# Feed-forward stage 1 of a hybrid decoder step on 8 cores: the order of the up products and the down tiles

## Chip, cores and metric

The kernel runs on the 8 cores of one Trainium2 chip; each core computes its own share and the cores do not talk to each other. The metric is the device time of the slowest core in microseconds, the median over runs.

## What is computed

One inference step of a decoder layer: a half-step feed-forward block, a projection with two kinds of attention, a merge, and a second half-step feed-forward block. The change touches only the first feed-forward block:

```python
def _half_ffn(h, g_pre, g_post, w_gate, w_up, w_down):
    u = _rms(h, g_pre)
    f = (jax.nn.silu(u @ w_gate) * (u @ w_up)) @ w_down
    return h + 0.5 * _rms(f, g_post)

hp = _half_ffn(hp, *ffn1)
qa, ka, va, qb, kb, vb, ga, gb = _split_in(_rms(hp, g_mix_pre[layer]), w_in[layer])
...
hp = _merge(hp, oa, ob, ga, gb, *out_w)
hp = _half_ffn(hp, *ffn2)
```

The model width is 1024, the hidden width 2816, the prompt has 512 tokens. In this first block every core computes all 512 columns (N = 512).

## The kernel before, in words

Each engine's program is written out by hand, and semaphores join them. Weights come as chunks of 128 x 2048 f32 (1 MB) in one stream, whose order is the list that `_stream_names()` returns. A chunk `u{j}` holds the gate and up columns of hidden tile j (22 tiles, j = 0 to 21), a chunk `d{b}` the down rows of hidden tiles 2b and 2b+1 (11 chunks). `AT[name]` is the position of a chunk in the stream.

Every f32 product is made of three fp32r products: weight high part x activation high part, high x low and low x high (`product`, L1355 to L1359). So each chunk is split first. SP loads it into one of R = 6 slots of `raw` (`load`). ScalarE writes the high part into one of HL = 3 slots of `w_hi` (`hi(i)`, L611), and GpSimd writes the low part, raw minus high, into `w_lo` in two instructions (`lo(i)`, L529). `hi(i)` may start only when TensorE has finished with chunk i - 3, since both lie in the same slot i % 3; `wait_through` waits for the last result of that chunk. TensorE waits at the head of each chunk until its low part is there (`wait_split`, `wait_low`). ScalarE, GpSimd and SP go through the stream strictly in its order.

The work of the stage:

- `up(j)` on TensorE: two results of 24 matmuls each, u{j}g and u{j}u, in banks 0 and 1 for even j, 2 and 3 for odd j.
- `down(b, t, ...)`: tile t of 8 of the down product, 6 matmuls each, in bank 4 + t % 4. So tile 4 uses the bank of tile 0, and `begin` makes TensorE wait until VectorE has read tile 0 out.
- `gate_up(j)` on VectorE: `gate_part` (L977) takes the gate result out of its bank, ScalarE applies Silu (`silu`, L662), and `up_part` takes the up result (L984), multiplies (L989), makes the high part (L992) and the low part (L994) of the hidden tile.
- `add_down` on VectorE: adds a down tile to the running sum `f` (L1005 for the first block, L1007 after it).

All engines loop over blocks b = 0 to 8 (BLK - 2 = 9 of them). Before, a block of TensorE is up(2b+2), up(2b+3), then the eight down tiles of b, which use hidden tiles 2b and 2b+1 of the block ahead. VectorE does gate_up(2b+2), gate_up(2b+3), then the eight additions. ScalarE walks the stream with `silu` ahead of `hi(i + HL)`. After the nine blocks comes a tail that the change leaves alone: up(20) for the first half of the columns, the eight tiles of d9, up(21) and up(20) for the other halves, d10, and the norm of the result. In the stream the tail is d9, u20, u21, d10.

The order of results within each bank is a list of its own (`_results`), from which the semaphore counts are taken.

Of the kernel before, what the change touches and what calls it, by code (L numbers as in the profile page):

```python
# [29 lines left out]
KD = D // P  # L30
# [7 lines left out]
BLK = KF // 2  # L38
# [32 lines left out]
HL = 3  # L71
# [15 lines left out]
def _stream_names():  # L87
    names = ["u0", "u1"]
    for b in range(BLK - 2):
        names += [f"u{2 * b + 2}", f"u{2 * b + 3}", f"d{b}"]  # L90
    names += [f"d{BLK - 2}", f"u{KF - 2}", f"u{KF - 1}", f"d{BLK - 1}"]
    names += ["kb0", "kb1", "vb0", "qb0", "qb1", "vb1", "ka0", "ka1", "ka2", "va0", "va1", "va2", "qa0", "qa1", "qa2"]
    names += [f"g{c}" for c in range(8)] + ["pa", "pb0", "pb1"] + [f"wo{c}" for c in range(4)]


    for b in range(UPS):
        parts = (2 * b, 2 * b + 1) if b < UPS - 1 else (2 * b,)
        names += [f"G{n}" for n in parts] + [f"V{n}" for n in parts]
        names += [f"D{n}" for n in (2 * b - 2, 2 * b - 1) if n >= 0]
    return names + [f"D{n}" for n in range(2 * (UPS - 1), BLK)]  # L100


STREAM = _stream_names()
AT = {name: n for n, name in enumerate(STREAM)}

# [8 lines left out]
def _results():  # L114
    order = [("sum_x", 7)]

    def up(j):
        return [(f"u{j}g", 2 * (j % 2)), (f"u{j}u", 2 * (j % 2) + 1)]

    order += up(0) + up(1)  # L120
    for b in range(BLK - 2):
        order += up(2 * b + 2) + up(2 * b + 3) + [(f"d{b}_{t}", 4 + t % 4) for t in range(KD)]

    def halves(names, g):
        return [(f"{name}_{g}", b) for name, b in names]


    even, odd = up(KF - 2), up(KF - 1)
    last = [(f"d{BLK - 1}_{t}", 4 + t % 4) for t in range(KD)]
    order += halves(even, 0) + [(f"d{BLK - 2}_{t}", 4 + t % 4) for t in range(KD)] + halves(odd, 0) + halves(even, 1)  # L130
    order += halves(last, 0) + halves(odd, 1) + [("post0", 0)] + halves(last, 1) + [("post1", 1)]
    order += [(f"kb_{t}", t) for t in range(4)] + [("vb0_0", 4), ("pre0", 6), ("pre1", 7), ("vb0_1", 5), ("tok", 6)]
    order += [("qb0", 7), ("qb1", 6), ("qbt0", 0), ("ht_0", 1), ("ht_1", 2), ("vb1_0", 4), ("qbt1", 3)]
    order += [("bs0", 0), ("bs1", 1), ("vb1_1", 5), ("ka0_0", 2), ("ka0_1", 3), ("bt0", 6), ("bs2", 4)]
    order += [("ka1", 7), ("ka2", 0), ("bo0", 1), ("bt1", 6), ("kat1", 2), ("bs3", 5), ("kat2", 3)]
    order += [("va0_0", 4), ("va0_1", 7), ("bo1", 1), ("bt2", 6), ("va1", 0), ("bo2", 1), ("bt3", 6), ("va2", 2)]
    order += [("qa0", 3), ("qa1", 4), ("qat0", 5), ("qa2", 0), ("qat1", 1), ("bo3", 7), ("gate0", 2), ("qat2", 3)]
    order += [("as0_0", 4), ("as0_1", 5), ("as1_0", 6), ("as1_1", 7), ("ss_a", 0), ("ss_b", 3)]
    order += [("gate1", 1), ("at0_0", 4), ("at0_1", 5), ("at1_0", 6), ("at1_1", 7), ("st_a", 0), ("gate2", 2)]
    order += [("ao0", 4), ("ao1", 5), ("st_b", 3), ("gate3", 0), ("so_a", 6), ("so_b", 7)]  # L140
    order += [("pa_0", 2), ("pa_1", 4), ("pb_0", 5), ("pb_1", 3), ("mt_0", 6), ("mt_1", 7), ("wo_0", 0), ("wo_1", 1)]
    order += [("ot_0", 2), ("ot_1", 4)]
    for b in range(UPS):
        order += [(f"Ug{b}", (3, 6)[b % 2])] + [(f"hh{b - 1}", (b - 1) % 2)] * (b > 0) + [(f"Uu{b}", (5, 7)[b % 2])]
    order += [(f"hh{UPS - 1}", (UPS - 1) % 2), ("D_0", 2), ("D_1", 4)]
    used = [0] * 8
    at = {}
    for name, b in order:
        at[name] = (b, used[b])
        used[b] += 1  # L150
    return at


RESULT = _results()


# [27 lines left out]
def step_program(nc, w_stream, x_t, gains_in, b_bias, b_bias_s, ident_in, mask_in, bias_in, s_bias_in, ka_cache,  # L184
# [28 lines left out]
    f = perm("f", [P, KD, N])  # L213
# [102 lines left out]
    with ctx:  # L316
# [43 lines left out]
        def half(g):  # L360
            return slice(g * HALF, (g + 1) * HALF)

        def columns(g):

            return slice(0, N) if g is None else half(g)

        def up_result(j, which, g):
            return f"u{j}{which}" + ("" if g is None else f"_{g}")

        def bank_of(result):  # L370
            return bank[RESULT[result][0]]

        def wait_full(eng, result):

            b, k = RESULT[result]
            eng.wait_ge(full[b], k + 1)

        def wait_read(eng, result):

            b, k = RESULT[result]  # L380
            eng.wait_ge(read[b], k + 1)
# [5 lines left out]
        def ends_block(chunk, kind):  # L387

            return chunk[0] == kind and chunk not in UNENDED
# [21 lines left out]
        def wait_through(eng, chunk):  # L411

            if chunk in UNENDED:
                eng.wait_ge(part_used, UNENDED.index(chunk) + 1)
            else:
                wait_full(eng, _last_result(chunk))

        def read_of(result):
            return read[RESULT[result][0]]

        def w_raw(chunk):
            return raw[:, AT[chunk] % R, :]

        def wait_raw(eng, chunk):

            n = AT[chunk]
            eng.wait_ge(raw_in[n % R], 16 * (n // R + (n % R >= PIECED)))
# [177 lines left out]
        def _(act):  # L605
            def hi(i):
                if i >= HL:

                    wait_through(act, STREAM[i - HL])
                wait_raw(act, STREAM[i])  # L610
                act.activation(w_hi[:, i % HL, :], w_raw(STREAM[i]), ACT.Copy).then_inc(hi_made, 1)  # L611
# [46 lines left out]
            def silu(j, g=None):  # L658

                wait_read(act, up_result(j, "g", g))  # L660
                x = sg[:, j % 2, columns(g)]
                act.activation(x, x, ACT.Silu).then_inc(sg_made, 1)  # L662

            for i in range(AT[f"d{BLK - 2}"]):
                c = STREAM[i]
                if c[0] == "u":
                    silu(int(c[1:]))
                hi(i + HL)

            def square_f(g, t):  # L670

# [242 lines left out]
            for i in range(AT["V1"], len(STREAM)):  # L914
                done = STREAM[i - HL]
                b = int(done[1:]) // 2 if ends_block(done, "G") else None
# [15 lines left out]
        def _(dve):  # L932
# [40 lines left out]
            def gate_part(j, g=None):  # L973
                result = up_result(j, "g", g)
                wait_full(dve, result)
                x = sg[:, j % 2, columns(g)]
                dve.tensor_tensor(x, bank_of(result)[:, 0:x.shape[1]], rinv[:, columns(g)],  # L977
                                  ALU.mult).then_inc(read_of(result), 1)
# [17 lines left out]
            def gate_up(j, g=None):  # L996
                gate_part(j, g)
                up_part(j, g)

            def add_down(result, t, at, first=False):  # L1000
                wait_full(dve, result)
                n = HALF if at != slice(None) else N
                src = bank_of(result)[:, 0:n]
                if first:
                    dve.tensor_copy(f[:, t, at], src).then_inc(read_of(result), 1)  # L1005
                else:
                    dve.tensor_tensor(f[:, t, at], f[:, t, at], src, ALU.add).then_inc(read_of(result), 1)  # L1007
# [1 line left out]
            gate_up(0)  # L1009
            gate_up(1)  # L1010
            for b in range(BLK - 2):
                gate_up(2 * b + 2)
                gate_up(2 * b + 3)
                for t in range(KD):
                    add_down(f"d{b}_{t}", t, slice(None), first=b == 0)
            gate_up(KF - 2, 0)
            for t in range(KD):
                add_down(f"d{BLK - 2}_{t}", t, slice(None))
# [299 lines left out]
            for i in range(AT["V1"], len(STREAM)):  # L1318
                done = STREAM[i - HL]
                b = int(done[1:]) // 2 if done[0] in "GV" else 0  # L1320
# [16 lines left out]
        def _(pe):  # L1337
# [45 lines left out]
            def up(j, g=None):  # L1383
                up_tile(j, 0, g)
                up_tile(j, 1, g)

            def down(b, t, at, result, ks=range(2)):
                top, low = parts(f"d{b}", 2)
                out = begin(result) if ks[0] == 0 else bank_of(result)
                for k in ks:  # L1390
                    mm = product(out[:, 0:at.stop - at.start], top[:, k, t * P:(t + 1) * P], low[:, k, t * P:(t + 1) * P],
                                 hid_hi[:, b % 2, k, at], hid_lo[:, b % 2, k, at], k == 0, k == 1)
                if ks[-1] == 1:
                    end(mm, result)

            def wait_down(b, hidden):
                wait_split(f"d{b}")
                pe.wait_ge(hid_made, hidden)
# [15 lines left out]
            feature_sum("sum_x", acc[:], N)  # L1414
            up_tile(1, 1)
            for b in range(BLK - 2):
                up(2 * b + 2)
                up(2 * b + 3)
                wait_down(b, 2 * b + 2)
                for t in range(KD):  # L1420
                    down(b, t, columns(None), f"d{b}_{t}")
            up(KF - 2, 0)
            wait_down(BLK - 2, 2 * (BLK - 2) + 2)
            for t in range(KD):
# [575 lines left out]
```

## Time and profile before

| what | value |
|---|---|
| median of 3 runs | 711.63 us (711.45 to 741.38) |
| the profiled execution, time | 712.1 us |
| the profiled execution, span of its slowest core (core 2) | 710.0 us |
| spans of the 8 cores | 705.6 to 710.0 us |
| busy share of PE, DVE, ACT, POOL | 94%, 64%, 40%, 55% |
| first feed-forward stage | from the start to about 400 us |
| the nine blocks of the loop on core 2 | about 38 to 337 us |

The span is the time between the first and the last instruction of a core; 2.1 us lie outside it. The page names engines PE (TensorE), PEld (its weight loads), DVE (VectorE), ACT (ScalarE), POOL (GpSimd) and SP (SyncE). PEclk is the granted clock of TensorE, 1.00 being 2.4 GHz and 0.50 being 1.2 GHz. A matmul's listed duration includes time in which it overlaps with its neighbours; the pace is read from the distance of two starts.

### The profile page before, as it was taken

How to read it: one execution, taken by the hardware profiler on the slowest of the kernel's cores; microseconds unless marked ns; L12 is line 12 of the kernel's file. 1: busy time of each engine (PE TensorE's matmuls, PEld its weight loads, DVE VectorE, ACT ScalarE, POOL GpSimd, SP SyncE). 2: the span in 40 equal slices, each digit the busy share in tenths (PEclk: the TensorE clock that was granted, in tenths of full speed). 3: DMA queues.
4: the chain of work that ended last, by engine and by line, in shares of the span. 5: the costliest groups of instructions: out<-in, count | busy, mean ns of one | idle time of the engine just before them, and what ended most of it. 6: DMA issues, size and time to landing. Idle time of an engine off the chain costs nothing.

```text
span 710.0 us, 8749 instructions; the slowest of 8 cores (705.6 to 710.0 us)
## 1 busy us (share of the span) xinstructions
PE 665.1 (94%) x3546; PEld 529.8 (75%) x3546; DVE 451.5 (64%) x460; ACT 282.0 (40%) x352; POOL 391.8 (55%) x175
## 2 busy tenths in 40 slices
PE   6999999999999999999996999999989887998995
PEld 5787878888888888888895999999956545544462
DVE  3596353535445363635447767754588777999995
ACT  4741222212212122121144645433647546766663
POOL 0675435345354453544248355552676545999993
PEclk8999999999999999999998899999999988999999
DMA  8963231322323323233111123453399965899950
GB/s 204 319 214 143 89 118 60 120 89 89 118 66 114 108 70 118 67 112 118 60 60 60 60 87 131 167 178 120 72 263 339 326 247 187 300 306 315 317 185 15
DMA packets 18804, 108.84 MB, mean 153 GB/s; under 512 B 3504, under 2 KB 4018, under 8 KB 6666
## 3 DMA queue, kind: packets, MB, share of 16 engines
q1 hardware_dynamic: 17980, 105.53, 44.9%
q0 software_dynamic: 640, 2.10, 0.8%
q10 hardware_dynamic: 144, 0.66, 0.3%
q8 instruction: 28, 0.46, 0.3%
q14 instruction: 12, 0.10, 0.0%
HBM read 107.32 MB, written 0.95 MB: 152 GB/s over the span
## 4 chain that ended last, share of the span: by engine, by line
PE 61%; DVE 28%; issue 3%; ACT 2%; DVEq 2%; DMA 2%; SPq 1%; ACTq 0%
PE bank L1357 20%; PE bank L1359 19%; PE bank L1358 19%; DVE w_lo L941 13%; DVE hid_lo L994 4%; DVEq L934 2%; DMA raw<-w_stream 2%; DVE h L1039 2%; ACT w_hi L621 1%; DVE acc L968 1%; DVE x_up L989 1%; DVE x_up L984 1%; DVE f L1007 1%; SPq L452 1%; PE bank L1458 1%
## 5 line engine op out<-in xcount | busy, mean ns | idle before, releaser
L529 POOL TENSOR_TENSOR w_lo<-raw,w_hi 128x1024 fp32r<-128x1024 f32 x68 | 172.3, 2555 | 188.0 <-ACT w_hi L611 188.0
L538 POOL TENSOR_TENSOR w_lo<-raw,w_hi 128x1024 fp32r<-128x1024 f32 x60 | 177.5, 2980 | 80.7 <-ACT w_hi L621 80.6
L941 DVE TENSOR_TENSOR w_lo<-raw,w_hi 128x1024 fp32r<-128x1024 f32 x60 | 169.0, 2838 | 39.0 <-ACT w_hi L621 38.9
L1357 PE MATMUL bank<-u_hi,w_hi 128*128 128x512 f32 (+2 forms) x464 | 168.3, 363 | 5.7 <-DVE w_lo L408 5.1
L1358 PE MATMUL bank<-u_lo,w_hi 128*128 128x512 f32 (+2 forms) x464 | 167.0, 360 | 0.0
L1359 PE MATMUL bank<-u_hi,w_lo 128*128 128x512 f32 (+2 forms) x464 | 166.8, 359 | 0.0
L621 ACT ACTIVATE w_hi<-raw 128x1024 fp32r<-128x1024 f32 x120 | 120.2, 1053 | 71.1 <-PE bank L1359 68.2
L611 ACT ACTIVATE w_hi<-raw 128x2048 fp32r<-128x2048 f32 x34 | 65.2, 1919 | 171.2 <-PE bank L1359 171.2
L1357 PEld LDWEIGHTS bank<-u_hi,w_hi 128*128 128x128 f32 x464 | 88.1, 190 | 19.7 <-DVE w_lo L408 5.3
L1358 PEld LDWEIGHTS bank<-u_lo,w_hi 128*128 128x128 f32 x464 | 88.2, 190 | 12.9 <-issue 0.2
L1359 PEld LDWEIGHTS bank<-u_hi,w_lo 128*128 128x128 f32 x464 | 88.2, 190 | 12.8
L1357 PE MATMUL bank<-w_hi,u_hi 128*128 128x256 f32 (+2 forms) x232 | 80.2, 346 | 5.5 <-DVE w_lo L941 4.2
L1357 PE MATMUL bank<-hid_hi,w_hi 128*128 128x512 f32 (+1 forms) x192 | 73.7, 384 | 8.6 <-DVE f L1007 7.1
L1358 PE MATMUL bank<-w_lo,u_hi 128*128 128x256 f32 (+2 forms) x232 | 79.0, 340 | 0.0
L1359 PE MATMUL bank<-w_hi,u_lo 128*128 128x256 f32 (+2 forms) x232 | 78.8, 340 | 0.0
L1358 PE MATMUL bank<-hid_lo,w_hi 128*128 128x512 f32 (+1 forms) x192 | 72.2, 376 | 0.0
L984 DVE TENSOR_TENSOR x_up<-bank,rinv 128x512 f32<-128x512 f32 (+1 forms) x24 | 15.5, 647 | 89.0 <-PE bank L1359 88.9
L1359 PE MATMUL bank<-hid_hi,w_lo 128*128 128x512 f32 (+1 forms) x192 | 72.1, 375 | 0.0
L1007 DVE TENSOR_TENSOR f<-f,bank 128x512 f32<-128x512 f32 (+1 forms) x88 | 53.1, 634 | 22.6 <-PE bank L1359 22.5
L1357 PEld LDWEIGHTS bank<-w_hi,u_hi 128*128 128x128 f32 (+1 forms) x232 | 44.1, 190 | 19.7 <-issue 12.9
L994 DVE TENSOR_TENSOR hid_lo<-x_up,hid_hi 128x512 fp32r<-128x512 f32 (+1 forms) x24 | 57.5, 2394 | 1.8
L1357 PEld LDWEIGHTS bank<-hid_hi,w_hi 128*128 128x128 f32 x192 | 36.9, 192 | 19.3 <-DVE f L1007 11.2
(234 smaller groups left out, 779.5 us busy)
## 6 DMA issues: line engine op xcount, KB each, us to landing
raw<-w_stream SPq DMA_DIRECT2D x94, 1024.0 KB, 6.1
h<-x_t SPq DMA_DIRECT2D x4, 512.0 KB, 9.7
raw<-w_stream SPq DMA_DIRECT2D x4, 256.0 KB, 10.8
raw<-w_stream SPq DMA_DIRECT2D x2, 512.0 KB, 12.1
bias_a<-bias_in ACTq DMA_DIRECT2D x1, 640.0 KB, 4.1
gain_rows<-gain_rows_in SPq DMA_DIRECT2D x1, 528.0 KB
key_a<-ka_cache SPq DMA_DIRECT2D x1, 416.0 KB, 6.7
y_o<-fo SPq DMA_DIRECT2D x2, 132.0 KB
```

The source lines that it names most:

```text
L529: done = pool.tensor_tensor(w_lo[:, i % HL, cols], w_raw(STREAM[i])[:, cols], w_hi[:, i % HL, cols].bitcast(F32), ALU.subtract)
L538: pool.tensor_tensor(w_lo[:, i % HL, cols], w_raw(c)[:, cols], w_hi[:, i % HL, cols].bitcast(F32), ALU.subtract).then_inc(lo_made, 1)
L611: act.activation(w_hi[:, i % HL, :], w_raw(STREAM[i]), ACT.Copy).then_inc(hi_made, 1)
L621: act.activation(w_hi[:, i % HL, cols], w_raw(c)[:, cols], ACT.Copy).then_inc(hi_made, 1)
L934: dve.drain()
L941: dve.tensor_tensor(w_lo[:, i % HL, cols], w_raw(c)[:, cols], w_hi[:, i % HL, cols].bitcast(F32), ALU.subtract).then_inc(low_made, 1)
L984: dve.tensor_tensor(x, bank_of(result)[:, 0:x.shape[1]], rinv[:, columns(g)], ALU.mult).then_inc(read_of(result), 1)
L994: dve.tensor_tensor(hid_lo[where], x, hid_hi[where].bitcast(F32), ALU.subtract).then_inc(hid_made, 1)
L1007: dve.tensor_tensor(f[:, t, at], f[:, t, at], src, ALU.add).then_inc(read_of(result), 1)
L1357: pe.matmul(out, a_hi, x_hi, start=first, stop=False)
L1358: pe.matmul(out, a_hi, x_lo, start=False, stop=False)
L1359: return pe.matmul(out, a_lo, x_hi, start=False, stop=last)
```

## The change

Each block of the loop is written in another order: up(2b+2), down tiles 0 to 3 of b, up(2b+3), down tiles 4 to 7 of b. The chunk d{b} moves ahead of u{2b+3} in the stream, the list of results and VectorE's loop follow, and ScalarE's loop is written out so that each `silu` stands where it stood. The tail is as before.

```diff
     for b in range(BLK - 2):
-        names += [f"u{2 * b + 2}", f"u{2 * b + 3}", f"d{b}"]
+        names += [f"u{2 * b + 2}", f"d{b}", f"u{2 * b + 3}"]
     names += [f"d{BLK - 2}", f"u{KF - 2}", f"u{KF - 1}", f"d{BLK - 1}"]
...
     for b in range(BLK - 2):
-        order += up(2 * b + 2) + up(2 * b + 3) + [(f"d{b}_{t}", 4 + t % 4) for t in range(KD)]
+        for half_of in range(2):
+            order += up(2 * b + 2 + half_of)
+            order += [(f"d{b}_{t}", 4 + t % 4) for t in range(4 * half_of, 4 * half_of + 4)]
...
-            for i in range(AT[f"d{BLK - 2}"]):
-                c = STREAM[i]
-                if c[0] == "u":
-                    silu(int(c[1:]))
-                hi(i + HL)
+            silu(0)
+            hi(HL)
+            silu(1)
+            hi(HL + 1)
+            for b in range(BLK - 2):
+                silu(2 * b + 2)
+                hi(AT[f"u{2 * b + 2}"] + HL)
+                silu(2 * b + 3)
+                hi(AT[f"d{b}"] + HL)
+                hi(AT[f"u{2 * b + 3}"] + HL)
...
             for b in range(BLK - 2):
-                gate_up(2 * b + 2)
-                gate_up(2 * b + 3)
-                for t in range(KD):
-                    add_down(f"d{b}_{t}", t, slice(None), first=b == 0)
+                for part in range(2):
+                    gate_up(2 * b + 2 + part)
+                    for t in range(4 * part, 4 * part + 4):
+                        add_down(f"d{b}_{t}", t, slice(None), first=b == 0)
...
             for b in range(BLK - 2):
-                up(2 * b + 2)
-                up(2 * b + 3)
-                wait_down(b, 2 * b + 2)
-                for t in range(KD):
-                    down(b, t, columns(None), f"d{b}_{t}")
+                for part in range(2):
+                    up(2 * b + 2 + part)
+                    if part == 0:
+                        wait_down(b, 2 * b + 2)
+                    for t in range(4 * part, 4 * part + 4):
+                        down(b, t, columns(None), f"d{b}_{t}")
```

On VectorE, one block (b = 1) before: gate_up(4) and gate_up(5) and the eight additions. Of the names, sg and x_up are scratch of the gate and up results, hid_hi and hid_lo the split hidden tile, f the sum, and bank4 to bank7 hold down tiles.

```order
L984 TENSOR_TENSOR x_up_72<-bank3,rinv_61 128x512 [waits full3]
L989 TENSOR_TENSOR x_up_72<-x_up_72,sg_71 128x512 [waits sg_made]
L992 CAST hid_hi_69<-x_up_72 128x512
L994 TENSOR_TENSOR hid_lo_70<-x_up_72,hid_hi_69 128x512
L1007 TENSOR_TENSOR f_68<-f_68,bank4 128x512 [waits full4]
L1007 TENSOR_TENSOR f_68<-f_68,bank5 128x512 [waits full5]
L1007 TENSOR_TENSOR f_68<-f_68,bank6 128x512 [waits full6]
L1007 TENSOR_TENSOR f_68<-f_68,bank7 128x512 [waits full7]
L1007 TENSOR_TENSOR f_68<-f_68,bank4 128x512 [waits full4]
```

The same place of VectorE now, from the end of gate_up(4) to the start of the second four additions (line numbers are 7 higher in the changed kernel):

```order
L1001 TENSOR_TENSOR hid_lo_70<-x_up_72,hid_hi_69 128x512
L1014 TENSOR_TENSOR f_68<-f_68,bank4 128x512 [waits full4]
L1014 TENSOR_TENSOR f_68<-f_68,bank5 128x512 [waits full5]
L1014 TENSOR_TENSOR f_68<-f_68,bank6 128x512 [waits full6]
L1014 TENSOR_TENSOR f_68<-f_68,bank7 128x512 [waits full7]
L984 TENSOR_TENSOR sg_71<-bank2,rinv_61 128x512 [waits full2]
L991 TENSOR_TENSOR x_up_72<-bank3,rinv_61 128x512 [waits full3]
L996 TENSOR_TENSOR x_up_72<-x_up_72,sg_71 128x512 [waits sg_made]
L999 CAST hid_hi_69<-x_up_72 128x512
L1001 TENSOR_TENSOR hid_lo_70<-x_up_72,hid_hi_69 128x512
L1014 TENSOR_TENSOR f_68<-f_68,bank4 128x512 [waits full4]
```

Before, all eight additions stood in a row behind the chain of the odd hidden tile. Now four stand behind the chain of the even one, so bank 4 is read out a whole `up` and more before tile 4 is due.

On ScalarE, the end of the loop before, from silu(18) to silu(20, 0). The w_hi rows are hi of d9, u20, u21; full1 and full3 tell that TensorE is through with an even and an odd u chunk, full7 that it is through with a d chunk, raw_in that the chunk has landed.

```order
L662 ACTIVATE sg_71<-sg_71 128x512 [waits read0]
L611 ACTIVATE w_hi_92<-raw_50 128x2048 [waits raw_in5,full1]
L662 ACTIVATE sg_71<-sg_71 128x512 [waits read2]
L611 ACTIVATE w_hi_92<-raw_50 128x2048 [waits raw_in0,full3]
L611 ACTIVATE w_hi_92<-raw_50 128x2048 [waits raw_in1,full7]
L662 ACTIVATE sg_71<-sg_71 128x256 [waits read0]
```

The same rows now:

```order
L664 ACTIVATE sg_71<-sg_71 128x512 [waits read0]
L613 ACTIVATE w_hi_92<-raw_50 128x2048 [waits raw_in5,full1]
L664 ACTIVATE sg_71<-sg_71 128x512 [waits read2]
L613 ACTIVATE w_hi_92<-raw_50 128x2048 [waits raw_in0,full7]
L613 ACTIVATE w_hi_92<-raw_50 128x2048 [waits raw_in1,full3]
L664 ACTIVATE sg_71<-sg_71 128x256 [waits read0]
```

The copy for u20 (the row with raw_in0) waited for u19, and waits for d8's last tile now; the one for u21 waited for d8, and waits for u19 now, behind the other on the engine.

## Rows read from the trace of the kernel before

**Rows 1.** The page, part 1: busy us, share of span, instructions.

```profile
PE 665.1 (94%) x3546; PEld 529.8 (75%) x3546; DVE 451.5 (64%) x460; ACT 282.0 (40%) x352; POOL 391.8 (55%) x175
```

**Rows 2.** Waits of PE, 0 to 400 us: us in total, times, longest.

```profile
PE bank L1357 <- DVE f L1007: 7.1, 11, 2.7
PE bank L1357 <- DVE w_lo L408: 5.1, 1, 5.1
...
PE bank L1357 <- DVE f L1005: 0.2, 1, 0.2
```

**Rows 3.** Timeline of PE around down tile 4 of block 0: start, duration, idle before.

```profile
60.38 0.39 PE L1357 MATMUL bank<-hid_hi,w_hi 128*128 128x512 f32 x1
...
65.59 0.39 PE L1359 MATMUL bank<-hid_hi,w_lo 128*128 128x512 f32 x1
66.18 0.50 PE L1357 MATMUL bank<-hid_hi,w_hi 128*128 128x512 f32 x1 [0.20 <-DVE f L1005]
...
71.80 0.39 PE L1357 MATMUL bank<-u_hi,w_hi 128*128 128x512 f32 x1
```

**Rows 4.** Timeline of DVE at the same place.

```profile
60.58 0.69 DVE L984 TENSOR_TENSOR x_up<-bank,rinv 128x512 f32<-128x512 f32 x1 [4.75 <-PE bank L1359]
...
62.63 2.89 DVE L994 TENSOR_TENSOR hid_lo<-x_up,hid_hi 128x512 fp32r<-128x512 f32 x1
65.45 3.13 DVE L1005 COPY f<-bank 128x512 f32<-128x512 f32 x5
```

**Rows 5.** Timeline of ACT: the split behind block 0, block 1 and block 8.

```profile
71.99 1.92 ACT L611 ACTIVATE w_hi<-raw 128x2048 fp32r<-128x2048 f32 x1 [9.50 <-PE bank L1359]
...
105.15 1.92 ACT L611 ACTIVATE w_hi<-raw 128x2048 fp32r<-128x2048 f32 x1 [9.47 <-PE bank L1359]
...
337.08 1.92 ACT L611 ACTIVATE w_hi<-raw 128x2048 fp32r<-128x2048 f32 x1 [9.45 <-PE bank L1359]
```

**Rows 6.** Timeline of POOL: splits with and without work of DVE beside them.

```profile
327.70 5.21 POOL L529 TENSOR_TENSOR w_lo<-raw,w_hi 128x1024 fp32r<-128x1024 f32 x2 [5.65 <-ACT w_hi L611]
339.07 4.76 POOL L529 TENSOR_TENSOR w_lo<-raw,w_hi 128x1024 fp32r<-128x1024 f32 x2 [6.17 <-ACT w_hi L611]
```

**Rows 7.** Timeline of PE at the end of block 8, the start of up(20).

```profile
336.88 0.28 PE L1357 MATMUL bank<-u_hi,w_hi 128*128 128x256 f32 x1
336.99 0.28 PE L1358 MATMUL bank<-u_lo,w_hi 128*128 128x256 f32 x1
```

**Rows 8.** Timeline of PE, the longest wait of the stage, near the start.

```profile
12.45 0.79 PE L1357 MATMUL bank<-u_hi,w_hi 128*128 128x512 f32 x1 [5.13 <-DVE w_lo L408]
```

**Rows 9.** Stretches of PE: us, busy (count), granted clock, DMA share, GB/s.

```profile
7.00:9.00 2.00, 0.32 (x3) 1.00 0.90 95
...
11.00:12.00 1.00, 0.00 (x0) 0.50 0.94 371
...
17.00:18.00 1.00, 1.00 (x5) 0.85 0.96 338
18.00:19.00 1.00, 1.00 (x6) 1.00 0.98 363
```

**Rows 10.** Core 6, the same wait, and a stretch behind it (five engines, then clock).

```profile
13.36 0.79 PE L1357 MATMUL bank<-u_hi,w_hi 128*128 128x512 f32 x1 [6.62 <-DVE w_lo L408]
...
19.00:20.00 1.00, 1.00 (x5) 0.74 (x4) 0.11 (x1) 0.42 (x2) 1.00 (x1) 0.74 0.96 348
```

**Rows 11.** One stretch, all engines: PE, PEld, DVE, ACT, POOL busy, then clock.

```profile
60.00:337.00 277.00, 275.19 (x1205) 225.00 (x1204) 136.35 (x155) 58.15 (x41) 126.80 (x50) 1.00 0.28 98
```

**Rows 12.** Timeline of PE, 256 columns at clock 0.50.

```profile
390.97 0.41 PE L1359 MATMUL bank<-hid_hi,w_lo 128*128 128x256 f32 x1
391.18 0.41 PE L1357 MATMUL bank<-hid_hi,w_hi 128*128 128x256 f32 x1
```

**Rows 13.** Timeline of DVE near the start: hidden tile 1.

```profile
46.30 2.72 DVE L994 TENSOR_TENSOR hid_lo<-x_up,hid_hi 128x512 fp32r<-128x512 f32 x1
```

**Rows 14.** All of POOL's L529 between 60 and 345 us: count, min/median/max ns.

```profile
L529 POOL TENSOR_TENSOR w_lo<-raw,w_hi x52: 2397/2407/2862, 62.6 to 341.4; 128x1024 fp32r<-128x1024 f32 x52
```

## The prediction

> **What bounds the kernel now.** I read the page's busy shares first: PE is busy 94% of the span, the next engine 64% [rows 1]. So what counts is where PE stands still, and the other engines matter only when PE waits for them. The waits of PE come next, for the first 400 us [rows 2]. Two groups stand out: 11 waits for VectorE's addition of a down tile (L1007) with one for L1005, and one wait of 5.1 us near the start. Of these 12, nine lie in the loop, one per block, 0.2 us each; the other three, with 7.3 - 9 x 0.2 = 5.5 us, belong to the tail after the loop, which the change does not touch.
>
> Third, the timeline around one of the nine [rows 3, 4]. In block 0 PE starts the down tiles at 60.38. Their 24th matmul starts at 65.59, so one takes (65.59 - 60.38) / 23 = 0.2265 us. Tile 4 should start at 65.82, but starts at 66.18: it needs bank 4, which VectorE reads only after the chain of the odd hidden tile, whose last step is a 2.89 us subtraction. The eight tiles end at 71.80, 11.42 us after their start, where 48 x 0.2265 = 10.87 would do. So one wait costs 0.55 us, more than the 0.20 in its row, because the pipeline restarts. The period of a block confirms it: 105.15 - 71.99 = 33.16 us [rows 5], and 144 x 0.2265 = 32.62 leaves 0.54.
>
> **What the change removes.** Tile 4 now stands behind up(2b+3), 24 + 48 matmuls after tile 0 began. Tiles 0 to 3 are added right behind the chain of the even tile. That chain lasts about 4.9 us (60.58 to 65.45, rows 4) and four additions take 2.6, so bank 4 is free some 5.6 us after tile 0 starts, and is wanted after 72 x 0.2265 = 16.3 us. Nine waits go: 9 x 0.53 = -4.8 us. Next in line is nothing on VectorE: the second four additions end about 1 us after the block, and bank 4 is wanted 10.9 us after the block's end.
>
> **What it moves: the splits.** This is the part that speaks against the change. A slot of w_hi and w_lo is free only when its chunk is used up. Before, chunks were used up in stream order, one each 10.9 us. Now chunk d{b} is held from the middle of the block to its end, across up(2b+3). The chunk three further on cannot be split before the block is over, and the one behind it queues behind it on ScalarE and GpSimd.
>
> A split costs: ScalarE starts 0.20 us after PE's next start would be (336.88 to 337.08, rows 5, 7), GpSimd at 339.07, and it is through after 4.76 us with VectorE idle, 5.2 us with VectorE's chain beside it [rows 6]. So a chunk is ready 6.95 to 7.4 us after the block's end.
>
> Inside the loop this chunk is d{b+1}, needed after up(2b+4), that is 10.9 us after the block's end: 3.5 us to spare. The next, u{2b+5}, is ready at about 12.5 and needed at 16.3. SP's loads follow the low parts six chunks back and the DMA engines are 28% busy here [rows 11], so a load is never late. The cost in the loop is 0, and if this cover of 3.5 us went, each microsecond beyond it would cost eight.
>
> At the end of the loop it is different. After d8 the stream has d9, u20, u21, while PE goes to up(20) first. d9 takes the slot of u18 and is split early. u20 takes the slot of d8. Before, it took that of u19, and its low part was there at 327.70 + 5.21 = 332.9, four microseconds before PE came at 336.88 [rows 6, 7]. Now ScalarE may copy u20 only when d8's tile 7 is done, exactly when PE asks for u20. PE can do nothing else, for its program is in order. The wait is 6.95 plus 0.1 for the restart: +7.05 us. Behind the waiting matmul stands the rest of the kernel. VectorE has only one addition in this time, so I take the 4.76 us. Behind it, u21 and d10 have the same distance to PE's need as before or a longer one, so nothing is regained or lost there.
>
> **The clock in that wait.** PE standing for 7 us may also lose its clock. The nearest case is the wait near the start [rows 8, 9]: PE stood from about 7.3 to 12.45, the granted clock fell to 0.50 (1.2 GHz) in that time, and PE worked on at 0.50 until 17.15, 4.7 us after it started again. On core 6 the clock is back only about the middle of 19 to 20, 6.2 us after the start at 13.36 [rows 10]. With 256 columns one matmul takes 0.12 us at 1.00 [rows 7] and 0.21 at 0.50 [rows 12], so 4.7 us at 0.50 lose 4.7 x (1 - 0.12/0.213) = 2.05 us. Bounds: 0 (no fall) and 6.2 us x 0.44 = 2.7. I take +2.05, since a wait of 5.1 us sufficed for the fall and this one is longer.
>
> The Trainium skill says the same in "TensorE: Matmul & The Clock Gate", Part 1 on the clock gate: the slow clock is the default state, and only sustained activity releases it. By that rule the long wait must be paid for twice, and the trace agrees (0.50 after the wait near the start).
>
> The same page, in "A second HAM failure mode: psum-queue depth-cycling", says that short idle times of PE between groups, made by cycling through banks, throw the clock back and forth. By that rule the nine small waits would cost clock as well, and removing them would give more than 4.8 us. The trace does not show it here: the granted clock is 1.00 over all of 60 to 337 us [rows 11].
>
> **The start of the loop.** d0's tile 0 now comes one up pair earlier, and needs hidden tile 1. VectorE ends it at 46.30 + 2.72 = 49.02 [rows 13]; PE would be there at 60.38 - 48 x 0.2265 = 49.51. It fits by 0.5 us, so 0, with at most one slipped GpSimd instruction (2.6 us, less the 0.5) as the upper bound: +2.1.
>
> **Sum.** Against the profiled execution's time of 712.1: -4.8 + 7.05 + 2.05 + 0 = +4.3, which gives 716.4. The profiled execution is 0.5 above the median of 711.63, so the prediction is 715.9 us, 0.6% slower. About 2% is what a measurement of this kernel can tell from no change, so this counts as within.
>
> **Rivals.**
> - The clock stays at 1.00 in the wait for u20. For it: near the start PE had done little but short filler matmuls before its wait, while here it comes from 270 us of dense work. Against: both waits shown, of 5.1 and 6.6 us, ended at 0.50. Sum -4.8 + 7.05 = +2.2: 713.9. Chance 0.10.
> - Faster: the wait for u20 does not reach the end of the kernel, as a later bound (the loads of the tail, or VectorE's chain) absorbs it. The place is behind up(20); the price is the whole -4.8: 706.8. Against it: all loads wait for low parts, which wait for PE, so they shift along. Chance 0.06.
> - The splits are late in every block. The mechanism is GpSimd held up by VectorE's accesses, so that d{b+1} takes over 10.9 us from the block's end in place of 7.4. It decides from 3.5 us of extra time per split on. At 1 us beyond it in eight blocks: +8 and 723.9; with 1.5 us beyond, slower by over 2%. Against it: all 52 of them between 60 and 345 us take 2.40 to 2.86 us, those with VectorE's work beside them included [rows 14], so two never take over 5.7. Chance 0.06.
> - The wait at tile 4 only moves, to tile 0 or to the bank of u{2b+3}. PE gains nothing and pays at u20: 712.1 - 0.5 + 9.1 = 720.7. VectorE has 10 us of room at both places, so 0.03.
>
> **How the numbers follow.** Forecast (one wait at u20 with a slow clock, nine waits gone) 0.75. Its own range is 714 to 719: the clock's 0 to 2.7, half of the start's 2.1, and about 0.5 for which core is slowest. With the rival of the full clock below and the moved wait above, 711.5 to 720.5 holds some 0.85. Faster by over 2% has no mechanism here: 0.01. Slower by over 2% needs late splits: 0.04. Within 2%: 0.95.
>
> **What would show it.** Right: PE has no wait for L1014 or L1012 between 40 and 330 us; block period 32.6 us; d8 ends near 332, some 5 us earlier than before; then PE waits some 7 us for GpSimd's low part of u20 and works on for a stretch with the clock at 0.50. Wrong in the first step: waits of 0.2 us remain in the loop. Wrong in the second: no wait for POOL near 332, or waits for it near each d{b+1}. Wrong in the third: clock 1.00 after the wait. The forecast fails as a whole if the time is below 711 or above 721.

## The result: 714.96 us, 0.5% slower

| | median | runs | ratio to before |
|---|---|---|---|
| before | 711.63 us (711.28 to 741.38) | 5 | |
| changed | 714.96 us (714.28 to 716.07) | 5 | 1.0048 [1.0037, 1.0060] |

The interval excludes no change, at a distance of 3.3 us; 715.9 us was predicted. Where the text below speaks of the mean core, it is the mean span over the cores and all comparable runs of a kernel, which varies less than that of the slowest core. The runs e1 to e6, r5 and r6 fell on chips that held the clock of a die (cores 0 to 3 or 4 to 7) lower in the kernel before as well; of those the waits are read, and the spans of the quieter die, the one with the higher clock (4 to 7 for e1 to e4 and r6, 0 to 3 for e5, e6 and r5), beside the same die of the kernel before.

The page of the changed kernel, part 1; the first line is the span of its slowest core, core 5:

```profile
span 712.6 us, 8749 instructions; the slowest of 8 cores (709.5 to 712.6 us)
## 1 busy us (share of the span) xinstructions
PE 661.0 (93%) x3546; PEld 530.3 (74%) x3546; DVE 429.1 (60%) x460; ACT 281.1 (39%) x352; POOL 387.1 (54%) x175
```

PE does the same 3546 matmuls in a longer span [rows 1]. VectorE is busy 22 us less for the same 460 instructions. The groups by shape say which (busy us, mean ns), first the changed kernel, 60 to 332 us, then the kernel before, 60 to 337 us:

```profile
L1001 DVE TENSOR_TENSOR hid_lo<-x_up,hid_hi 128x512 fp32r<-128x512 f32 x17 | 29.4, 1731 | 1.3
...
L994 DVE TENSOR_TENSOR hid_lo<-x_up,hid_hi 128x512 fp32r<-128x512 f32 x17 | 49.2, 2897 | 1.3
```

These 17 subtractions took 2.9 us in the mean before, and 1.73 now. e5 below shows why.

The waits of PE, 0 to 400 us, changed kernel, core 5 (total, times, longest), which answer to [rows 2]:

```profile
PE bank L1364 <- POOL w_lo L531: 6.7, 1, 6.7
PE bank L1364 <- DVE w_lo L410: 5.5, 1, 5.5
PE bank L1364 <- DVE f L1014: 5.5, 3, 2.7
```

The waits for f fell from twelve to three, and these three are those of the tail. A wait of 6.7 us for GpSimd's low part is new. The timeline shows it, and the splits behind it (ACT and POOL of the same core):

```profile
332.27 0.39 PE L1366 MATMUL bank<-hid_hi,w_lo 128*128 128x512 f32 x1
339.39 0.58 PE L1364 MATMUL bank<-u_hi,w_hi 128*128 128x256 f32 x1 [6.73 <-POOL w_lo L531]
...
332.70 3.71 ACT L613 ACTIVATE w_hi<-raw 128x2048 fp32r<-128x2048 f32 x2 [9.52 <-PE bank L1366]
...
334.69 9.29 POOL L531 TENSOR_TENSOR w_lo<-raw,w_hi 128x1024 fp32r<-128x1024 f32 x4 [16.53 <-ACT w_hi L613]
```

d8's last matmul starts at 332.27, ScalarE copies u20 from 332.70 on, and PE goes on at 339.39. Against [rows 5, 7]: ScalarE also started right at the end of d8 before, but for u21, and PE was already working on u20. Now the copy is that of u20, and u21 follows at once. The clock in the stretches around it (PE busy, granted clock):

```profile
334.00:336.00 2.00, 0.00 (x0) 1.00 0.00 0
336.00:338.00 2.00, 0.00 (x0) 0.83 0.00 0
338.00:340.00 2.00, 0.61 (x3) 0.50 0.00 0
340.00:342.00 2.00, 2.00 (x11) 0.50 0.76 213
342.00:343.00 1.00, 1.00 (x7) 0.50 0.99 410
343.00:344.00 1.00, 1.00 (x6) 0.50 0.51 213
344.00:346.00 2.00, 2.00 (x19) 0.97 0.36 66
346.00:350.00 4.00, 4.00 (x25) 1.00 0.57 233
```

The clock falls during the wait and comes back about 344.1, 4.7 us after PE started again, as near the start [rows 9]. d9 starts at 347.30, that is 7.91 us after the restart. At the pace of 0.12 us per matmul the 48 matmuls need 5.76, so 2.15 us went to the clock.

In the loop nothing waits any more. The stretch on core 5 that answers to [rows 11]:

```profile
60.00:332.00 272.00, 272.00 (x1201) 225.22 (x1201) 113.51 (x152) 56.00 (x41) 117.58 (x48) 1.00 0.28 96
```

PE is busy 272.00 of 272. From the first down tile at 49.62 to the end of d8 at 332.49 it takes 282.9 us; before, from 49.51 to 336.88, it took 287.4. That is 4.5 us less for the same 1248 matmuls.

### The profile page after: what moved, and what is told of

It is laid out like the page before. It is cut to its first block, busy times and chain, and to the rows that moved or that the text cites. A ratio compares the mean times of both kernels' runs of the same rounds, so it can differ in the third digit from the quotient of the medians.

```text
span 712.6 us, 8749 instructions; the slowest of 8 cores (709.5 to 712.6 us)
## 1 busy us (share of the span) xinstructions
PE 661.0 (93%) x3546; PEld 530.3 (74%) x3546; DVE 429.1 (60%) x460; ACT 281.1 (39%) x352; POOL 387.1 (54%) x175
## 4 chain that ended last, share of the span: by engine, by line
PE 67%; DVE 21%; ACT 3%; issue 2%; DVEq 2%; DMA 2%; SPq 1%; POOL 1%; ACTq 0%
PE bank L1364 21%; PE bank L1366 21%; PE bank L1365 21%; DVE w_lo L948 13%; DVEq L941 2%; DMA raw<-w_stream 2%; DVE h L1046 2%; ACT w_hi L623 1%; DVE acc L975 1%; DVE u_lo L955 1%; POOL w_lo L531 1%; SPq L454 1%; PE bank L1564 1%; SPq L458 1%; DVE hid_tok L1314 1%
## 5 line engine op out<-in xcount | busy, mean ns | idle before, releaser
L531 POOL TENSOR_TENSOR w_lo<-raw,w_hi 128x1024 fp32r<-128x1024 f32 x68 | 167.6, 2493 | 196.2 <-ACT w_hi L613 196.2
L540 POOL TENSOR_TENSOR w_lo<-raw,w_hi 128x1024 fp32r<-128x1024 f32 x60 | 177.5, 2979 | 79.9 <-ACT w_hi L623 79.9
L1366 PEld LDWEIGHTS bank<-u_hi,w_lo 128*128 128x128 f32 x464 | 89.0, 192 | 12.8
L984 DVE TENSOR_TENSOR sg<-bank,rinv 128x512 f32<-128x512 f32 (+1 forms) x24 | 15.5, 646 | 87.7 <-PE bank L1366 87.6
L664 ACT ACTIVATE sg<-sg 128x512 f32<-128x512 f32 (+1 forms) x24 | 14.3, 597 | 131.0 <-DVE sg L984 131.0
L1364 PEld LDWEIGHTS bank<-w_hi,u_hi 128*128 128x128 f32 (+1 forms) x232 | 44.1, 190 | 19.6 <-issue 12.8
## 6 DMA issues: line engine op xcount, KB each, us to landing
raw<-w_stream SPq DMA_DIRECT2D x2, 512.0 KB, 12.5
```

Of the source, the lines that this page charges most:

```text
L531: done = pool.tensor_tensor(w_lo[:, i % HL, cols], w_raw(STREAM[i])[:, cols], w_hi[:, i % HL, cols].bitcast(F32), ALU.subtract)
L540: pool.tensor_tensor(w_lo[:, i % HL, cols], w_raw(c)[:, cols], w_hi[:, i % HL, cols].bitcast(F32), ALU.subtract).then_inc(lo_made, 1)
L1364: pe.matmul(out, a_hi, x_hi, start=first, stop=False)
L1366: return pe.matmul(out, a_lo, x_hi, start=False, stop=last)
```

## Experiments

The loss is put down to one thing, that the chunk u20 takes the slot of d8, and the gain to another, that VectorE's read of tile 0 no longer stands behind a chain of 5 us. The runs undo each by itself.

### The last block in the old order (e1, r2)

Blocks 0 to 7 in the changed order, block 8 as before, in all lists:

```diff
-    for b in range(BLK - 2):
+    for b in range(BLK - 3):
         names += [f"u{2 * b + 2}", f"d{b}", f"u{2 * b + 3}"]
+    names += [f"u{KF - 4}", f"u{KF - 3}", f"d{BLK - 3}"]
```

> Blocks 0 to 7 in the changed order, block 8 (up 18, up 19, d8) in the order before, in the stream too, so that u20 takes the slot of u19 again. Theory (eight bank waits gone at 0.50 to 0.53 us each, and the whole loss comes from u20 taking d8's slot): no wait of PE for w_lo near 332, 711.6 - 4.1 + 0 = 707.5 us. Rival (the interleaving itself costs something in the loop, or the gain is absorbed later): 711 us or more.

> e1 again (blocks 0 to 7 in the changed order, block 8 in the order before). The first time its loop had stretches with the clock under 1.00 that the kernel with the stream in the order before had not on the same die. Theory of the slot (loss only from u20): 707.5 us, and with respect to the changed kernel 7 us less. Rival (the changed stream brings clock dips): dips here too, and in the changed kernel, and none in the addition-ahead kernel.

The 729.0 us of the first run are not read. The second gave 708.09 us, ratio 0.9939 [0.9916, 0.9962]; the mean core 703.1 against 707.4 of the kernel before. The waits of PE in this run, 0 to 400 us, and a stretch of PE at the place of the former wait:

```profile
PE bank L1375 <- DVE w_lo L412: 6.7, 1, 6.7
PE bank L1375 <- DVE f L1021: 5.7, 4, 2.7
```

```profile
330.00:344.00 14.00, 14.00 (x86) 1.00 0.41 136
```

The wait for POOL is gone, one wait for f is back (4 in place of 3: block 8's), the clock is 1.00 all through. Eight waits less are worth 4.3 us of the mean core, 0.54 each. The loss of the change came from this one place, as expected. Clock dips in the loop, the rival of r2, do not appear in this run's profile. On the first chip they do: the quieter die of e1 took 712.6 us at a clock of 0.959, beside 709.1 at 0.973 for the kernel before, 3.5 us longer where 4.1 less were expected. e4's die had no dips there (0.972), and why is open.

### Only the last block in the new order (e6, r6)

The opposite of the one before: the stream ends `d7, u18, d8, u19`, and blocks 0 to 7 are as before.

> Only block 8 in the changed order, blocks 0 to 7 as before. Theory (terms add up: eight bank waits stay, one goes, the whole loss of the change comes from this block): 711.6 - 0.5 + 6.8 + 2.0 = 719.9 us, the mean core 8.3 us over the kernel before. Rival (part of the loss is spread over the loop): less than 717 us.

> e6 again (only block 8 in the changed order); the chip of the first run held the clock of most cores under 1.00, its waits were one of 6.7 us for u20 and seven short ones for f. Theory (the terms add up): one bank wait gone, -0.5, the wait of 6.8 us and 2.0 us of slow clock: the mean core 8.3 us over the kernel before, about 720 us. Rival (part of the loss is made up later, as with the fillers): 717 us or less.

The medians are 759.39 and 744.51 us, beside 754.99 and 737.01 of the kernel before on the same chips. The waits are as expected (r6, core 4, 40 to 380 us):

```profile
PE bank L1369 <- POOL w_lo L534: 6.7, 1, 6.7
PE bank L1369 <- DVE f L1015: 1.4, 7, 0.2
PE bank L1369 <- DVE f L1013: 0.2, 1, 0.2
```

On the quieter die of r6 the mean core took 720.4 us, against 711.6 of the kernel before on the same die: +8.8, where 8.3 was expected. The mean clock of this die was 0.958 here and 0.963 in the kernel before, so the number is a rough one, and so is that of e6 on its quieter die (728.6 against 719.0, +9.6, clocks 0.938 and 0.947). That of r6 lies near the sum -0.5 + 6.9 + 2.0, and neither shows the rival's smaller loss.

### The new work order with the old stream (e2, r5)

```diff
-        names += [f"u{2 * b + 2}", f"d{b}", f"u{2 * b + 3}"]
+        names += [f"u{2 * b + 2}", f"u{2 * b + 3}", f"d{b}"]
...
-                hi(AT[f"d{b}"] + HL)
                 hi(AT[f"u{2 * b + 3}"] + HL)
+                hi(AT[f"d{b}"] + HL)
```

> The changed order of the products and additions, with the weight stream and the splits in the order before (u, u, d). Then u20 waits for up 19, which ends 5.4 us ahead of d8's last tile. Theory (the stall is the distance from the release of the slot to PE's need): nine bank waits gone, -4.6; u20 ready 7.0 - 5.4 = 1.6 us after d8, a wait of 1.6 us with the clock kept at 1.00; d0, split one place later, is ready at about 51.3 where PE comes at 49.5: +1.8. Sum 711.6 - 4.6 + 1.6 + 1.8 = 710.4 us. Rival (the stall at u20 has another cause, the order on PE): 714 to 715 us with a wait of 6.7.

> e2 again (changed product order, stream in the order before), on the quieter die 707.7 against 709.1 for the mean core. Theory: nine bank waits gone (-4.5), 0.5 to 1.8 us at d0, 1.8 us at u20 with the clock at 1.00: 709.4 to 710.7 us. Rival: 714 to 715 us with a long wait at u20.

The medians are 730.73 and 752.4 us, beside 721.0 and 754.99 of the kernel before on the same chips: 9.7 us longer and 2.6 shorter, set by the dies with the lower clock and not read further. On the quieter die of e2 the mean core took 707.7 against 709.1: -1.4, with the clock of both at 0.973. Expected was -1.2. PE on core 4 of this die, at d0 and at u20, and in the stretches around the second wait:

```profile
50.53 0.50 PE L1364 MATMUL bank<-hid_hi,w_hi 128*128 128x512 f32 x1 [0.48 <-POOL w_lo L531]
...
336.21 0.39 PE L1364 MATMUL bank<-u_hi,w_hi 128*128 128x256 f32 x1 [1.84 <-POOL w_lo L531]
```

```profile
334.00:338.00 4.00, 2.16 (x17) 1.00 0.20 37
338.00:342.00 4.00, 4.00 (x36) 1.00 0.55 229
```

In this kernel u20 has the slot of u19, which is free 5.4 us before d8 ends, and the wait is 1.84 us in place of 6.73. The clock stays at 1.00 on core 4, and so it does on 5 and 7; on core 6 it falls even after this short wait (0.66 in the mean of 335 to 340 us). So the wait is the time of a split, some 7 us from the release of the slot to the low part, less the distance between that release and PE's need. The work order alone does not make it. At d0 the wait came out at 0.48 us where 1.8 was expected.

r5 gave the same wait of 1.8 us for u20 on its quieter die, but not the gain: 726.5 us against 719.0, 7.4 longer where 1 to 2 less were expected, with the clock of the whole kernel at 0.931 against 0.947 and that of 60 to 330 us at 0.91 to 0.93. On the same die the loop of e5 and e6, which both have waits in it, ran at 0.99 to 1.00. On e2's and e4's quieter die, and on the chip of r1 to r4, a loop without waits ran at 1.00. So the 4.5 us of the nine waits are shown where the clock of the loop is 1.00 and not elsewhere, and what lowers it on some chips is open.

### Only the stream in the new order (e5)

Stream and ScalarE's loop as in the change, products and additions as before.

> Only the stream and the splits in the changed order (u, d, u); products and additions in the order before. Theory (slots and GpSimd decide): nine bank waits stay; u{2b+5} is ready about 11.8 us after the block's end and needed at 10.9, a wait of about 0.9 us in each of eight blocks, +7 to +8; u20 waits 6.8 us for d8's slot, +8.8 with the clock. Sum 711.6 + 7.5 + 8.8 = 728 us. Rival (the stream's order is harmless without the new product order): 712 to 715 us.

It measured 755.44 us beside 754.99 of the kernel before; this time decides nothing, nor does that of its quieter die (726.6 against 719.0, at clocks 0.953 and 0.947). The waits of PE do (core 0, 40 to 380 us):

```profile
PE bank L1362 <- POOL w_lo L529: 12.2, 9, 6.7
```

Eight waits of about 0.69 us for the late u{2b+5} and the one of 6.7 for u20 are there, as the theory says. But half of the expectation was wrong: no wait for f is left, and nine were expected to stay. The timeline of DVE and POOL, core 0, shows why; the subtraction of an even hidden tile, that of the odd one of the same block, and the splits:

```profile
88.10 2.89 DVE L999 TENSOR_TENSOR hid_lo<-x_up,hid_hi 128x512 fp32r<-128x512 f32 x1
...
99.93 0.69 DVE L999 TENSOR_TENSOR hid_lo<-x_up,hid_hi 128x512 fp32r<-128x512 f32 x1
...
88.04 5.21 POOL L529 TENSOR_TENSOR w_lo<-raw,w_hi 128x1024 fp32r<-128x1024 f32 x2 [1.42 <-ACT w_hi L611]
110.76 9.47 POOL L529 TENSOR_TENSOR w_lo<-raw,w_hi 128x1024 fp32r<-128x1024 f32 x4 [17.51 <-ACT w_hi L611]
```

The same subtraction takes 2.89 us when it starts behind a GpSimd instruction of 2.6 us, and 0.69 with GpSimd idle. With the new stream two splits run back to back at the start of a block, and GpSimd is idle from 93.2 to 110.8, when the odd tile's chain runs. So the bank wait has two causes that are both needed: the place of the addition, and GpSimd's split beside the chain. The new stream removes it even without the new work order. That is also why VectorE is busy 22 us less in the changed kernel. There the odd tiles' subtraction takes 0.69 too, as in block 0 (DVE, core 5), and nine times 2.2 us is 20 of the 22:

```profile
68.19 0.69 DVE L1001 TENSOR_TENSOR hid_lo<-x_up,hid_hi 128x512 fp32r<-128x512 f32 x1
```

This is the rule of the Trainium skill, "SBUF — State Buffer", section "SBUF: two separate sides": a VectorE instruction with two SBUF inputs and a GpSimd instruction that reads SBUF take turns at one pair of ports, and the one that comes second waits for the whole of the other. The trace agrees: 2.89 us for the subtraction that starts 0.06 us behind one of GpSimd, 0.69 for the one with GpSimd idle.

### Fillers in the wait for u20 (e3, r3), and the changed kernel again (r1)

```diff
+            keep_clock(begin(f"u{KF - 2}g_0"), 30)
             up(KF - 2, 0)
```

> The changed kernel with 30 filler matmuls (128 columns, on constants, into the bank that up 20 writes next) ahead of up 20, about 6.5 us of PE work inside the wait for u20. Theory (the wait is paid twice, the second time by the slow clock): clock 1.00 after the wait, the wait ends at the same time, 2.1 us less than the changed kernel: about 712.9 us. Rival (the slow clock is hidden by something behind it): 715 us as the changed kernel.

> e3 again (30 fillers inside the wait for u20). Theory: 2.1 us less than the changed kernel on the same chip, with the clock at 1.00 behind the fillers. Rival: the same time as the changed kernel.

> The changed kernel once more, beside the next three on one chip. Theory: 3 to 4 us over the kernel before where the clock of the loop is 1.00, by the same accounts: bank waits gone (-4.5), a wait of 6.7 to 6.9 for u20, then 3 to 5 us with the clock at 0.50 (+2.1). On a chip where the loop's clock dips below 1.00 the distance is larger; what causes the dips is not known, and this run shows whether the changed order has them on the chip in question.

The 735.83 us of e3 are not read. In the second round, on one chip, the changed kernel took 714.88 us (ratio 1.0040 [1.0025, 1.0056]), the one with fillers 714.75 (1.0039 [1.0025, 1.0054]). The rival's number, then, though the clock did what the theory says. Core 0 with fillers, the stretches behind them (five engines, then the clock), and its start of fillers and of d9 (the view counts 60 instructions for the 30 fillers):

```profile
336.00:340.00 4.00, 3.93 (x34) 3.74 (x33) 0.00 (x0) 0.00 (x0) 4.00 (x2) 1.00 0.26 63
340.00:344.00 4.00, 4.00 (x34) 3.96 (x33) 0.60 (x2) 0.42 (x1) 2.42 (x2) 1.00 0.61 215
```

```profile
330.85 6.86 PE L1414 MATMUL bank<-ones 128*128 128x128 f32 x60
...
343.62 0.40 PE L1364 MATMUL bank<-hid_hi,w_hi 128*128 128x512 f32 x1
```

From the end of d8 to d9 it takes 12.8 us on every core. In r1 it takes, over the eight cores, 7.2 to 8.5 us from the restart to d9, 7.8 in the mean, and 14.7 with the wait. So 1.9 us are saved at d9. But the mean core of all runs gains 1.0 (711.1 to 710.1), and the slowest nothing. From d9 to the end the cores take 365.7 us with fillers and 364.6 without, in the profiled runs. Between 500 and 600 us PE waits more often and the clock falls once more, so the difference might arise there. Cores 1 and 3, 550 to 600 us (PE busy, clock), first r1, then r3, then the first profile of the changed kernel:

```profile
550.00:600.00 50.00, 40.87 (x253) 0.90 0.81 279
550.00:600.00 50.00, 40.59 (x260) 0.93 0.76 270
```

```profile
550.00:600.00 50.00, 40.66 (x251) 0.86 0.75 257
550.00:600.00 50.00, 40.65 (x251) 0.86 0.76 261
```

```profile
550.00:600.00 50.00, 40.80 (x253) 0.86 0.83 279
550.00:600.00 50.00, 40.77 (x251) 0.86 0.78 273
```

Over all eight cores and both stretches the clock missing is (1 - clock) x 50 us, in the mean 5.6 us in r1 and 7.1 in r3. But it is 7.3 in the first profile of the changed kernel and 7.1 in that of the kernel before, both without fillers. So 5.6 and 7.1 lie within what profiles without fillers show, and where the missing microsecond goes is open. What is shown: the fillers remove the slow clock at u20, and the end of the slowest core does not move.

### The addition ahead of the chain's last step (e4, r4)

The order before everywhere, except that VectorE adds tile 0 of a block between the high part and the low part of the odd hidden tile:

```diff
-                gate_up(2 * b + 3)
-                for t in range(KD):
+                gate_part(2 * b + 3)
+                up_part(2 * b + 3, between=lambda: add_down(f"d{b}_0", 0, slice(None), first=b == 0))
+                for t in range(1, KD):
```

> The order before everywhere; only VectorE's addition of down tile 0 of each block stands ahead of the last step (hid_lo) of the odd hidden tile in place of behind it. Theory (the wait at tile 4 comes from the position of this addition behind hid_lo, which lasts 2.9 us while GpSimd works): nine waits gone, nothing added, 711.6 - 4.6 = 707.0 us, block period 32.64. Rival (bank 5 or another wait takes its place): waits of PE for f stay, 711 us.

> e4 again (order before, the addition of tile 0 ahead of hid_lo). On the quieter die its mean core took 705.1 against 709.1 of the kernel before, -4.0. Theory: 4.0 to 4.6 us less than the kernel before, 707 us. Rival (a PE without any wait in the loop has its clock lowered, which eats the gain): 709 us or more, with the clock of 60 to 330 us under 1.00.

e4's median is 726.5 us; its quieter die took 705.1 against 709.1. r4 gave 707.04 us, ratio 0.9930 [0.9903, 0.9957], the mean core 702.4 against 707.4. The timeline of DVE (r4, core 0, block 1), and the stretch of 60 to 330 us of PE:

```profile
93.70 0.43 DVE L992 CAST hid_hi<-x_up 128x512 fp32r<-128x512 f32 x1
94.21 0.69 DVE L1009 TENSOR_TENSOR f<-f,bank 128x512 f32<-128x512 f32 x1
94.81 2.30 DVE L996 TENSOR_TENSOR hid_lo<-x_up,hid_hi 128x512 fp32r<-128x512 f32 x1
```

```profile
60.00:330.00 270.00, 270.00 (x1193) 1.00 0.31 96
```

The addition of 0.69 us fits into time in which the subtraction would only have stood behind GpSimd: that takes 2.30 now in place of 2.90. PE has no wait in the loop, and no split is later than before. The block period is 103.04 - 70.40 = 32.64 us, from ScalarE's copies behind the blocks:

```profile
70.40 1.92 ACT L611 ACTIVATE w_hi<-raw 128x2048 fp32r<-128x2048 f32 x1 [8.96 <-PE bank L1362]
...
103.04 1.92 ACT L611 ACTIVATE w_hi<-raw 128x2048 fp32r<-128x2048 f32 x1 [8.96 <-PE bank L1362]
```

This is the whole gain without the loss. It is faster than the kernel before by 5.2 us in the median on the same chip (712.2) and by 5.0 of the mean core, where the mechanism gives 4.5; the last half microsecond is not explained. It also beats the changed kernel, by 7.8 us.

## Why the prediction was right, and one term too large

- **Nine bank waits go, -4.8.** Right; it measured -4.5 (287.4 to 282.9). 0.50 per block came out, since the pace is 0.2267 us a matmul and not 0.2265, which over 144 matmuls takes off 0.03. In r2 it is 0.54 for one of eight.
- **Splits in the loop cost nothing.** Right. No wait for w_lo in the nine blocks of any run with the new work order and the new stream. The second chunk, u{2b+5}, is ready earlier than the 12.5 us that were forecast: on core 5 the copies behind block 0 start at 71.58 and both low parts are done at 73.58 + 9.47 = 83.05, some 11.7 us after the block's end, with 4.6 to spare. With the old work order (e5) PE asks for it at 10.9, and it is late by 0.69 us.
- **The wait for u20, +7.05.** Right; 6.73 in the row, and 339.39 - 332.49 = 6.9 with the restart. r2, r6 and e2 show the cause from three sides.
- **The slow clock, +2.05.** The size at the place was right: 2.0 us over eight cores (7.8 - 5.76), 2.15 on core 5. As a term of the sum it was too large. Fillers that remove it bring 1.0 us of the mean core and 0.1 of the slowest. The sum was +4.3, and +3.3 was measured (3.7 for the mean core). The distance between r1 and r2 in the mean core is 711.1 - 703.1 = 8.0, and less 6.9 and plus the 0.5 of one bank wait it leaves 1.6 for the clock. The step that was mis-sized is this one: a microsecond lost at this place was taken as one lost at the end. It is worth between 0.1 and 1.6 us by the runs at full clock, about 2.4 by the rough r6, and why it is not the whole 2.0 is open.
- **The start of the loop, 0.** Right: no wait at d0 between 36 and 60 us.
- **The reason for the bank wait was half told.** The prediction put it down to the place of the addition behind a chain of 4.9 us. That the chain is this long only since GpSimd splits beside it, and that the new stream alone removes the wait, was not seen; it would not have changed the number.
- **The rivals.** Full clock in the wait: refuted by the stretches (0.50), and only by them, since the measured 714.96 lies 0.9 us below the forecast of 715.9 and 1.1 above this rival's 713.9; the time alone does not choose. Absorbed altogether, 706.8: refuted. Late splits in every block: refuted. The moved wait: refuted, PE is busy 272.00 of 272.

The clock of the loop was 1.00 before and after, so removing the nine short waits gave no clock back. The rule on bank cycling in the Trainium skill ("TensorE: Matmul & The Clock Gate", "A second HAM failure mode: psum-queue depth-cycling") would have given more than the 4.5 us, and this trace does not bear it out.

## What to carry to other kernels

When consumption is reordered, follow each buffer slot to the end of the loop, not only through its steady state: a slot held longer is free to refill later, and the first consumer behind the loop may ask for just that one. The loss sat in one of nine blocks and outweighed the gain of all nine. A short wait for an engine's queue can be removed in that queue: here one addition ahead of one long instruction did it, and no new wait of PE appeared in the loop.

## What was not expected of the hardware

- The subtraction for hid_lo takes 0.69 or 2.9 us depending on whether GpSimd is at work, so moving GpSimd's work in time changes VectorE's chains: 22 us of VectorE's busy time in the changed kernel.
- A wait of 1.8 us left the clock at 1.00 on three of four cores and not on the fourth (e2); those of 6.73 us lowered it on all eight cores of the changed kernel.
- After such a wait the time until d9 differed from core to core, 7.2 to 8.5 us, with the same work.
